# A two-layer decoder trunk on one core: U products of two pieces joined to 512 columns, and queues reordered at the edges of the layers

## What was changed

- **U joined.** `xh` and `xl` become the two halves of one tile `xx` (128 x 8 x 2 x 256). For the 47 pairs 17 to 63 of each layer `hidden_wide` replaces `hidden`: high weights by all 512 columns of `xx`, then low weights by the 256 of `xh`. The first group of the pair goes to bank 4 and the second to bank 5. So a bank's second half holds high by low, its first half the two others.
- **The halves are added.** `gelu_wide`: ScalarE copies the second halves of both banks to `GL`; VectorE adds them to the first halves in PSUM (`halves_added`); ScalarE's Gelu runs in place in PSUM (for pairs 32 and 48 into `GL`). `weigh_wide` multiplies with the gates in PSUM and makes `Wh` and `Wl` from there. The next `hidden_wide` waits for `w_ok` of the pair ahead of it (for pairs 17, 33 and 49 for its Gelu). ScalarE converts each half of the next U slot between these steps, and the V slot's halves on both sides of `gates_out`.
- **Where a quarter opens**, VectorE adds the halves and weighs before it makes the next one-hots.
- **Routing.** VectorE's low pieces of pairs 8, 9 and 10 move to behind `ge_in`, ahead of the comparison, and behind the gates; one more U block runs ahead of the routing's matmuls; in the first quarter's spreads a U block follows spreads 1, 4, 7, 10 and 13, and pair 16 comes behind the last.
- **Prologue.** Slot 0, the identity, x in two halves, the norm columns, slot 1, then the rest. The 12 zero matmuls are gone. The first chunk takes its inputs in passes of 2, 1 and 1 groups.
- **Remainder copy.** ScalarE copies chunk `I_REM` and takes the roots of `I_KSW` before it converts half of `I_DQ`.
- **Embedding.** `pl` is made by VectorE; ScalarE makes `ph` before it converts `S_PLEP`, and converts gate chunk 1 before the squares. The other conversions of gate chunks follow the sigmoids.
- **Layer boundary.** In the first layer the last gate chunk goes through the inputs group by group (`last_gate_chunk`) and gives groups of x free (`x_free`), so that the next layer's first slot and inputs 0 and 1 are made before its last sigmoid.

The diff, cut to its core:

```diff
-        xh = sb("xh", [P, DC, SEQ], F32R)
-        xl = sb("xl", [P, DC, SEQ], F32R)
+        xx = sb("xx", [P, DC, 2, SEQ], F32R)
+        xh, xl = xx[:, :, 0, :], xx[:, :, 1, :]
...
+        def summed(j):
+            return psum[:, 4:6, j * SEQ:(j + 1) * SEQ]
...
+            sp.dma_start(ring[:, 0, :], stream[0]).then_inc(slot_ld[0], 16)
+            sp.dma_start(kst[:, 0:K_TRI], consts[:, 0:K_TRI]).then_inc(ld_id, 16)
+            for c in range(2):
+                sp.dma_start(h[:, :, c * 512:(c + 1) * 512], x_rows[:, :, c * 512:(c + 1) * 512]).then_inc(ld_x[c], 16)
+            sp.dma_start(sm[:, :, 0:M_POS], col_rows[:, :, 0:M_POS]).then_inc(ld_norm, 16)
+            sp.dma_start(ring[:, 1, :], stream[1]).then_inc(slot_ld[1], 16)
...
-                    keep_clock(12, 4)
...
+                def hidden_wide(i, p):
+                    w = [a.rearrange("p (e k n) -> p e k n", e=2, k=DC) for a in parts(L, u_slot(p))]
+                    if isinstance(i, int) and (2 * i + p) % QP == 1:
+                        pe.wait_ge(gelu_ok, L * PAIRS + 2 * i + p)
+                    else:
+                        pe.wait_ge(w_ok, L * PAIRS + 2 * i + p)
+                    for e in range(2):
+                        half(L, u_slot(p), e, i)
+                        for k in range(DC):
+                            pe.matmul(bank(4 + e, 512), w[0][:, e, k, :], xx[:, k, :, :].rearrange("p a t -> p (a t)"),
+                                      start=(k == 0), stop=False, skip_group_check=True)
+                            ins = pe.matmul(bank(4 + e, SEQ), w[1][:, e, k, :], xh[:, k, :], start=False, stop=(k == DC - 1),
+                                            skip_group_check=True)
+                    ins.then_inc(slot_used, 1)
...
-                for p in range(1, EARLY + 1):
+                for p in range(1, EARLY + 2):
                     hidden(0, p)
...
-                    if n % 2 and n > 1:
-                        hidden(0, EARLY + 1 + n // 2)
+                    if n in AFTER:
+                        hidden(0, AFTER[n])
+                hidden(0, QP)
...
+                hidden_wide(0, LEAD)
+                def rounds(quarter, i):
+                    for k in range(2):
+                        p = quarter * QP + k
+                        weighted(i, p)
+                        if quarter < QUARTERS - 1:
+                            spread_wide(q0 + (quarter + 1) * NB + 2 * i + k, k)
+                        hidden_wide(i, p + 2)
...
-                high_half(L, IN_SLOT[I_DQ], 0, 0)
                 used(act, L, IN_SLOT[I_REM])
                 act.activation(rem[0:REM, :], bank(chunk_bank(I_REM), SEQ, parts=REM), ACT.Copy).then_inc(rem_ok, 1)
                 roots(I_KSW)
+                high_half(L, IN_SLOT[I_DQ], 0, 0)
...
+                def gelu_wide(i, p):
+                    used(act, L, u_slot(p) + 4 * i)
+                    g = GL[:, p % 2, :].rearrange("p (e t) -> p e t", e=2)
+                    act.activation(g, summed(1), ACT.Copy).then_inc(hc_ok, 1)
+                    if not isinstance(i, int) or p < PAIRS - 1:
+                        high_half(L, u_slot(p + 1), i, 0)
+                    act.wait_ge(hs_ok, L * (PAIRS - QP - 1) + 2 * i + p - QP)
+                    to = g if isinstance(i, int) and (2 * i + p) % QP == 0 else summed(0)
+                    act.activation(to, summed(0), ACT.Gelu).then_inc(gelu_ok, 1)
+                    if not isinstance(i, int) or p < PAIRS - 1:
+                        high_half(L, u_slot(p + 1), i, 1)
...
+                        gelu_wide(i, p + 1)
+                        high_half(L, v_slot(p + 1), i, 0)
+                        if quarter < QUARTERS - 1:
+                            gates_out(quarter + 1, i, k)
+                        high_half(L, v_slot(p + 1), i, 1)
...
+                high(L, S_PLEG + 1)
                 square_rows(L, 2)
...
                 dve.tensor_tensor(c16, c16, last(gden[:, 0, :, :], TOPK), ALU.subtract).then_inc(ge_in, 1)
+                low_lead(EARLY)
...
+                low_lead(EARLY + 1)
                 n2 = T * PH * TOPK // 2
...
+                    dve.tensor_tensor(summed(0), summed(0), g, ALU.mult).then_inc(w1_ok, 1)
...
+                    dve.tensor_copy(hi_, summed(0)).then_inc(w2_ok, 1)
+                    dve.wait_ge(w2_ok, n + 1)
+                    dve.tensor_tensor(lo_, summed(0), hi_.bitcast(F32), ALU.subtract).then_inc(w_ok, 1)
...
+                def halves_added(i, p):
+                    n = L * (PAIRS - QP - 1) + 2 * i + p - QP
+                    dve.wait_ge(hc_ok, n)
+                    dve.tensor_tensor(summed(0), summed(0), GL[:, p % 2, :].rearrange("p (e t) -> p e t", e=2),
+                                      ALU.add).then_inc(hs_ok, 1)
```

More of the change, by code:

```diff
@@ L89 @@
 EARLY = 8
-assert NB == QP
+AFTER = {1: EARLY + 3, 4: EARLY + 4, 7: EARLY + 5, 10: EARLY + 6, 13: EARLY + 7}
+assert NB == QP and max(AFTER.values()) == QP - 1
 M_NORM = 0
@@ new lines, in first_chunk @@
+                for ms in passes:
+                    for t in range(T):
+                        for m in ms:
+                            if t == 0:
+                                pe.wait_ge(xt_ok, 4 * n + m + 1)
+                                if halves[m] not in halves[:m]:
+                                    half(L, s, halves[m])
+                            for k in (2 * order[m], 2 * order[m] + 1):
+                                ins = product(bank(b, CHUNK, at=t * CHUNK), [a[:, k, t * P:(t + 1) * P] for a in (xh, xl)],
+                                              [a[:, k, :] for a in wv], t == 0 and k == 2 * order[0], k == 2 * order[3] + 1,
+                                              skip_group_check=True)
+                    if ms == passes[0] and middle is not None:
+                        middle()
@@ new lines, in first_chunk, with last_gate_chunk @@
+                return ins
+            def last_gate_chunk(b, L, s):
+                wv = [a[:, 0:DC * CHUNK].rearrange("p (k n) -> p k n", k=DC) for a in parts(L, s)]
+                for m in range(4):
+                    if m % 2 == 0:
+                        half(L, s, m // 2)
+                    for t in range(T):
+                        for k in (2 * m, 2 * m + 1):
+                            ins = product(bank(b, CHUNK, at=t * CHUNK), [a[:, k, t * P:(t + 1) * P] for a in (xh, xl)],
+                                          [a[:, k, :] for a in wv], t == 0 and k == 0, k == DC - 1, skip_group_check=True)
+                    if m < 3:
+                        ins.then_inc(x_free, 1)
@@ L883, in _ @@
                         ins = first_chunk(0, L, S_PLEG, 4 * L + 3)
+                    elif i == N_PLEG - 1 and L < LAYERS - 1:
+                        ins = last_gate_chunk(i, L, S_PLEG + i)
                     else:
@@ L901, in square_rows @@
                 else:
-                    act.wait_ge(ld_x, 16)
+                    for c in range(2):
+                        act.wait_ge(ld_x[c], 16)
                 for t in range(T):
@@ L1750, in body @@
                             ahead(quarter, i, k)
-                            weigh(i, quarter * QP + k + 1)
+                            halves_added(i, quarter * QP + k + 1)
+                            weigh_wide(i, quarter * QP + k + 1)
                             pieces_added(quarter + 1, i, k)
-                    with dve.Fori(0, QP // 2 - 1) as i:
+                    low(0, quarter * QP)
+                    halves_added(0, quarter * QP + 1)
+                    weigh_wide(0, quarter * QP + 1)
+                    ahead(quarter, 0, 0)
+                    pieces_added(quarter + 1, 0, 0)
+                    body(0, (1,))
+                    with dve.Fori(1, QP // 2 - 1) as i:
                         body(i, range(2))
```

154 lines of the change are left out of this document (73 added, 81 removed).

## What the kernel has to compute

```
for i in range(2):
    a    = rmsnorm(h);  cols = a @ W_in[i]                 # 2844 columns for three groups of attention heads
    h    = h + concat[FoX | NSA | Diff] @ W_out[i]
    x    = rmsnorm(h)
    q    = x @ w_q                                          # 8 heads x 2 halves x 128
    the 16 best of 128 keys for each half, the 16 best of their 256 sums: expert numbers and gates
    h    = h + sum over the chosen (token, expert) of gate * gelu(x . u[expert]) * v[expert]    # 16384 experts
    h    = h + sigmoid(rmsnorm(h) @ W_g[i]) * (p[i] @ W_p[i])          # per-layer embedding
```

## The kernel as it stood

| | |
|---|---|
| median of 3 runs | 2129.86 us (2129.5 to 2130.44) |
| the profiled execution, its time / its span | 2136.08 us / 2134.3 us |
| TensorE busy | 2063.9 us, 97% |
| VectorE busy | 1632.9 us, 77% |
| ScalarE busy | 954.9 us, 45% |
| GpSimd busy | 854.2 us, 40% |
| mean granted TensorE clock | 0.988 of 2.4 GHz |

### Its profile

How to read it: one execution, slowest core, us unless ns; L and a number is a source line. 1 busy time by engine, 2 the same in 40 slices (tenths; PEclk the granted TensorE clock), 3 DMA queues, 4 the chain that set the end, 5 groups by cost and what they waited for, 6 DMA issues and landing times.

```text
span 2134.3 us, 44490 instructions
## 1 busy us (share of the span) xinstructions
PE 2063.9 (97%) x16926; PEld 1884.4 (88%) x16926; DVE 1632.9 (77%) x2755; ACT 954.9 (45%) x1423; POOL 854.2 (40%) x360
## 2 busy tenths in 40 slices
PE   6999989999999999999989999799999999999998
PEld 6989989888998999999889899797889898989997
DVE  4472898998998999666354738989899989977773
ACT  5574433334444444343555644343344444444344
POOL 4535730004344444444555277100044444344444
PEclk9999999999999999999999999899999999999999
DMA  6415432444455544555444044334455444555552
GB/s 242 141 39 179 155 135 109 160 165 172 177 183 174 183 177 183 177 185 189 159 161 156 21 158 160 117 130 168 157 177 177 177 178 177 177 178 189 184 192 104
DMA packets 48521, 342.59 MB, mean 161 GB/s; under 512 B 5536, under 2 KB 6560, under 8 KB 7200
## 3 DMA queue, kind: packets, MB, share of 16 engines
q1 hardware_dynamic: 47984, 337.94, 44.2%
q10 hardware_dynamic: 432, 3.21, 0.4%
HBM read 340.08 MB, written 1.05 MB: 160 GB/s over the span
## 4 chain that ended last, share of the span: by engine, by line
PE 87%; DVE 5%; ACT 3%; issue 2%; POOL 1%; DMA 1%; SPq 0%; DVEq 0%; ACTq 0%; POOLq 0%
PE psum L455 26%; PE psum L456 25%; PE psum L457 25%; PE psum L778 2%; PE psum L787 1%; POOL wl L375 1%; ACT wh L363 1%; DVE wl L375 1%; DMA ring<-stream 1%; PE psum L681 1%; PE psum L615 1%; PE psum L748 1%; PE psum L549 1%; PE psum L547 1%; DVE arena L1672 1%
## 5 line engine op out<-in xcount | busy, mean ns | idle before, releaser
L375 POOL TENSOR_TENSOR wl<-ring,wh 128x1024 fp32r<-128x1024 f32 x336 | 829.5, 2490 | 1238.4 <-ACT wh L363 1235.1
L363 ACT ACTIVATE wh<-ring 128x1024 fp32r<-128x1024 f32 x628 | 627.9, 1047 | 377.6 <-PE psum L457 365.0
L455 PE MATMUL psum<-xh,wh 128*128 128x256 f32 (+1 forms) x2320 | 669.1, 288 | 13.1 <-DVE wl L375 12.2
L456 PE MATMUL psum<-xl,wh 128*128 128x256 f32 (+1 forms) x2320 | 660.4, 285 | 0.0
L457 PE MATMUL psum<-xh,wl 128*128 128x256 f32 (+1 forms) x2320 | 660.3, 285 | 0.0
L455 PEld LDWEIGHTS psum<-xh,wh 128*128 128x128 f32 (+1 forms) x2320 | 447.9, 193 | 15.4 <-issue 13.8
L456 PEld LDWEIGHTS psum<-xl,wh 128*128 128x128 f32 (+1 forms) x2320 | 448.3, 193 | 1.3
L457 PEld LDWEIGHTS psum<-xh,wl 128*128 128x128 f32 (+1 forms) x2320 | 447.6, 193 | 0.2
L455 PE MATMUL psum<-wh,Wh 128*128 128x512 f32 (+1 forms) x1056 | 412.9, 391 | 4.2 <-POOL Wl L1236 2.0
L456 PE MATMUL psum<-wl,Wh 128*128 128x512 f32 (+1 forms) x1056 | 408.7, 387 | 0.0
L457 PE MATMUL psum<-wh,Wl 128*128 128x512 f32 (+1 forms) x1056 | 407.6, 386 | 0.0
(11 more groups left out here) (236 smaller groups left out, 2031.7 us busy)
## 6 DMA issues: line engine op xcount, KB each, us to landing
ring<-stream SPq DMA_DIRECT2D x318, 1024.0 KB, 4.8
arena<-keys ACTq DMA_DIRECT2D x2, 1024.0 KB, 6.8
smr<-rows SPq DMA_DIRECT2D x1, 1090.0 KB, 10.9
smr<-rows ACTq DMA_DIRECT2D x1, 1090.0 KB, 5.3
h<-x SPq DMA_DIRECT2D x1, 1024.0 KB, 5.0
out<-h SPq DMA_DIRECT2D x4, 256.0 KB, 2.1
sm<-cols SPq DMA_DIRECT2D x1, 728.0 KB, 9.0
kst<-consts SPq DMA_DIRECT2D x1, 495.5 KB, 7.7
```

Of the source, the lines that this page charges most:

```text
L363: nc.scalar.activation(wh[:, buffer_of(L, n), c], ring[:, (L * SLOTS + n) % RING, c], ACT.Copy).then_inc(hi_ok, 1)
L375: eng.tensor_tensor(wl[:, b, c], ring[:, (L * SLOTS + n) % RING, c], wh[:, b, c].bitcast(F32), ALU.subtract).then_inc(done, 1)
L455: pe.matmul(o, a[0], b[0], start=start, stop=False, **kw)
L456: pe.matmul(o, a[0], b[1], start=False, stop=False, **kw)
```

## A guess before measuring

TensorE, busy 97% of the span, was taken as the bound. Terms 17.6 + 1 + 14.8 + 5 + 7.2 + 9 = 54.6 us gave 2081.5 us; 6.2 less for the median gave 2075 us, range 2062 to 2091.

## Timing with the edit

New time over old: 0.9817, so faster.

The changed kernel takes 2091.07 us (median of 4 executions, 2089.74 to 2091.9) where the kernel before takes 2129.86: a ratio of 0.9817, with a 95% interval of 0.98 to 0.9834. It is faster by 38.8 us; the forecast was 54.6 us faster, and the time lies at the upper edge of the stated range, 2062 to 2091. Five more executions of it in a later comparison have a median of 2093.34 us and a ratio of 0.9805 (0.9792 to 0.9819).

The account below looks back on a forecast made before the run.

Parts of the forecast that it names:

- The last step, the offset: Whole kernel: the median stands 6.2 us below the profiled execution, taking the forecast from 2081.5 to 2075 us.
- Term 1: U blocks: joined products save 11.7 ns per removed start, 17.6 us over 94 pairs; quarter edges add 1 us.
- One sign of being wrong: U blocks: forecast wrong if 512 columns of xx start further apart than 228 ns.
- The chain: From U block's end to weighed pair: 4.6 us, covered by V block and spread, so TensorE does not wait.
- Rival (c): U chain late because VectorE's PSUM operations wait for GpSimd: 132 us lost, 2207 us in all; chance 0.04.
- Term 2: Routing and first-quarter spreads: earlier remainders and spreads by threes save 7.4 us a layer, 14.8 in all.
- Term 3: Prologue: new load order starts products at 10.7 us, 7.4 sooner, 1.5 back in the cold array; 5 us gained.
- Term 4: Remainder copy: going first on ScalarE saves 3.6 us a layer, 7.2 in all; 5.2 without the clock.
- Term 5: Layer ends: embedding's low part on VectorE, earlier gate conversion, chunk by input group; 9 us, from 5 to 11.
- (a): U blocks: the join gives nothing, its start cost belonging to columns or x buffer; 2093 us, chance 0.08.
- (b): Spreads, prologue, copy, boundary: new waits and halved clock eat the order changes; +21 us, 2096 us, chance 0.13.
- Rival (d): Last quarter: chain fits but is late by a few tenths, 0.15 us a round, 5 us; no separate chance.

Follow-up runs that it names:

- its reverse: Changed kernel with the joined pairs' Gelu result, gate product, cast and remainder in SBUF instead of PSUM: 2347.18 us, ratio 1.101.
- by twos: Changed kernel with a U block after every second spread from the first pair on, and the first V weights' remainder ahead of the last two one-hots: 2087.68 us, ratio 0.9781.

## Afterwards

### Why the prediction was right, and 16 us too low

The direction and the main mechanism held, and the range just: its upper edge was 2091, and the later median of 2093.34 is beyond it. 2075 us was forecast and 2091.07 measured: 16 us, of which 7 are one step of the sum and the rest is mostly routing.

**The last step, the offset.** "The median stands at 2129.86, 6.2 below: 2075 us." This took the 6.2 us between profile and median as a constant of the method. It went with the clock: the profiled execution had 0.988 and was of the longer group, and the timed ones, by their times, were of the shorter. That all of them were is chance, as half of the later executions are not. The changed kernel's profiled execution (0.996) stood 0.8 us below its median. So the step failed by 7.0 us. Against the profiled spans the change gained 45.8 us; 38.8 by the medians.

**Term 1, the join: 17.6 and 1.** In place of 18.6 the join alone gave 17.2 us by the stages, and undoing it 17.5. The quarters as a whole gained 18.6 (9.31 us a layer), but 1.45 us of that belong to the layer ends, since the run with those undone gives it back before the embedding product. The 17.2 are 15.9 us of shorter U blocks and 1.3 at the four quarter openings inside these stretches, 0.32 us each (a round of 12.10 us beside 11.78 before). The start cost was not one number: 0.20 us a U block beside a spread is some 12 ns a removed start, 0.11 in the last quarter some 7, where 11.7 was forecast for both; the V block was too good a model there. One sign of being wrong that I had set, 512 columns of `xx` further apart than 228 ns, did appear (230 to 241 ns in most steps), and it means a smaller term, not none. The other price was further off: by the Trainium skill ("TensorE: Matmul & The Clock Gate", Back-to-back issue gap) the term was 3.8 us. That section gives its formula for an isolated matmul; here the trace and that rule differ, at 7 to 12 ns a removed start against 2.5, and the trace decides.

**The chain: right.** 4.6 us forecast, 4.64 measured, no wait of TensorE. The premise, PSUM operands don't wait for GpSimd, was tested by its reverse. Rival (c) was the right mechanism for SBUF operands, and I had priced it too low, 132 us against 256: the chain came at 8.0 us and not 7.2, product and cast waited and not product and remainder, and the waits brought half-clock time.

**Term 2, routing: 14.8, measured 8.4 by the two profiles** (4.1 and 4.3 us a layer; the stretch to the first V block, after 0.9 and 0.8 us that the remainder copy gives back in it, and 1.1 of half clock in the first layer's attention). Undoing it costs 10.6 us by the median; by the stages up to the first V block 12.1 against the one profile of the changed kernel and 8.4 against the other, so single executions blur this size by 2 us either way. The first steps came as forecast: pairs 8 and 9 without a gap, 1.73 us of wait for prod_ok (1.6). The group did not: 10.35 us, not 9.9. Timeline of TensorE in the changed kernel:

```profile
319.04 0.97 PE L800 MATMUL psum<-arena 128*128 128x32 f16 x32 [1.57 <-DVE arena L1741]
...
320.22 0.55 PE L466 MATMUL psum<-xx,wh 128*128 128x256 f32 x1 [0.21 <-DVE wl L377]
```

The wait before the third spread is 1.57, not 1.3, and 0.2 behind it: with the spreads 4.5 us beside a U block of 5.83. That makes 1.8 us a layer. The U block from 320.22 on took 7.11 us (mean granted clock 0.79): 1.3 more, the lower bound "if the clock halves in that pattern", met once in the first layer and twice in the second (half-clock stretches from 319.7, 1354.0 and 1388.1 on). The taking by threes itself was likely the poorer choice: by twos the median is 3.4 us lower than the first median of the changed kernel.

**Term 3, prologue: 5, measured 5.5 to 5.6.** Timelines of the changed kernel, which answer to the earlier trace rows:

```profile
7.80 3.65 PE L487 MATMUL psum<-kst,h 128*128 128x128 f32 x16 [7.80 <-DMA h<-x]
...
11.20 0.58 PE L466 MATMUL psum<-wh,xx 128*128 128x256 f32 x1
```

The first product stands at 11.20 (10.7 forecast), 6.9 us sooner, and 1.4 are lost again.

**Term 4, remainder copy: 7.2; 7.1 by the two profiles, 5.9 by undoing it.** The wait fell from 2.57 and 2.69 us to 0.46 in each layer, but a new one of 0.66 and 0.56 us stands behind it, which I had not seen; and 1.1 us of what the profiles show is not given back by undoing it. I had written 7.2 with the clock and "5.2 without the clock"; the 5.9 lies between.

**Term 5, layer ends: 9; 8.2 by the two profiles, 9.5 by undoing them.** At the boundary (which answers to the earlier trace rows) the 1.59 us wait became 0.41 and 0.65.

**Not foreseen:** 1.1 us of half clock in the first layer's attention, and 0.6 us gained in the first quarter.

The sum again, by the two profiles: 5.6 + 7.1 + 8.2 + 17.2 + 8.4 - 1.1 + 0.6 = 46.0 against the 45.8 of the spans. Of the rivals, (a) is out by two runs. The time of (b), 2096, lies near, but its mechanism is not what happened: of its four parts only the halved clock among the spreads came, at 1.3 us in the first layer and not 6. Rival (d), a chain late by some tenths in the last quarter, is out: no TensorE row of its rounds waits, and what its round is over the forecast lies in the U block's own steps (352 ns for 347.7). The five runs that undo one part lie 20.1, 10.6, 6.4, 4.1 and 10.0 us above the first median of the changed kernel, 51 in all, for a whole of 39 to 41. That is no proof that the parts overlap: the baseline counts five times, and against the later median of the changed kernel, 2093.34, the five come to 40. By their stages they give 17.5, 8.4 to 12.1, 5.5, 5.9 and 9.5. Nor is half-clock time shown to be what they share: three of the five profiles have the same granted clock, 0.994, as the changed kernel's second one. The join adds up wherever it is measured; the other parts are known to some 2 us each. Open is also why the changed kernel and all its variants have a half-clock stretch at 148 to 154 us that both profiles of the kernel before lack. The join alone brings it, at 157.2 (its stages before stand 7.7 us later), and so does the version without the join, at 147.9; in the second layer the kernel before has it at the same place too, at 1214.8.

The best version is the one by twos, 2087.7 us: 0.9781 of the kernel before. Its interval overlaps the changed kernel's (0.9762 to 0.9801 against 0.98 to 0.9834 and 0.9792 to 0.9819), so that it is 3 to 6 us better is likely and not certain.

### What to carry to other kernels

Read the granted clock of the profiled execution beside its time before setting a sum against the median; an offset between them is not a constant and may be the very stretches that the change removes. Price a chain that must end before the next block by where its operands lie: under GpSimd's subtractions a VectorE operation on SBUF alone cost the rest of the GpSimd instruction here, one with an operand in PSUM nothing more. Take a start cost from the place where the new block will stand: it was 12 ns beside a spread and 7 without one. And when waits of TensorE go, look whether VectorE is busy all the while: then a better clock or order only moves the wait.

### What the runs showed of the hardware

- A VectorE operation with both operands in SBUF, or a cast there, begun during a GpSimd subtraction of 2.4 to 2.6 us, ended only behind it: 2.28, 2.39, 2.77 us instead of 0.69 and 0.43. Two float16 products took 2.95 us instead of 0.76. With an operand in PSUM it stayed at 0.69 to 0.70 under the same subtraction.
- Half-clock stretches inside a layer lasted 3.4 to 10.2 us each. Where TensorE had been waiting for more than half of a stretch (busy 3.81 of 9.20 us), dummy matmuls in the waits brought the granted clock from 0.69 to 1.00; in the second layer they left 3.4 of 10.2 us at half clock.
- Executions of the kernel before on one chip fall into two groups whose medians are 5 us apart and that go with the granted clock, 0.991 and 0.988; those of the changed kernel, with fewer waits on TensorE, lie within 0.994 to 0.997 and 4.7 us.
